# Router interleaved with the last dense block, a rearranged end, and 26 unread products on TensorE

**Profiler page.** How to read it: one execution, slowest core, us unless ns; L and a number is a source line. 1 busy time by engine, 2 the same in 40 slices (tenths; PEclk the granted TensorE clock), 3 DMA queues, 4 the chain that set the end, 5 groups by cost and what they waited for, 6 DMA issues and landing times.

```text
span 519.5 us, 6524 instructions
## 1 busy us (share of the span) xinstructions
PE 451.1 (87%) x2246; PEld 284.2 (55%) x2246; DVE 237.9 (46%) x617; ACT 143.7 (28%) x244; POOL 81.8 (16%) x82
## 2 busy tenths in 40 slices
PE   4899999999999699992789999999999998787821
PEld 3688888888888588892333334433433433233320
DVE  3736838347845744127243245336434622011196
ACT  3464336344262532654001110111111010111014
POOL 1403535002500300011111020110110011100000
PEclk9899999999999899995579999999999999899975
DMA  8523398622122139954779999999999999997624
GB/s 312 176 67 98 101 375 266 204 89 62 62 81 81 40 112 399 380 219 187 285 303 375 413 422 417 417 419 419 419 417 420 421 419 420 417 419 291 237 95 162
DMA packets 33402, 141.80 MB, mean 273 GB/s; under 512 B 5809, under 2 KB 6081, under 8 KB 21088
## 3 DMA queue, kind: packets, MB, share of 16 engines
q1 hardware_dynamic: 28224, 132.13, 64.5%
q0 software_dynamic: 4720, 9.14, 5.1%
q10 hardware_dynamic: 432, 0.19, 0.1%
HBM read 134.04 MB, written 14.68 MB: 286 GB/s over the span
## 4 chain that ended last, share of the span: by engine, by line
PE 74%; SPq 8%; DVE 8%; DMA 7%; issue 2%; ACT 1%; DVEq 0%; POOLq 0%; ACTq 0%
PE ps_bank L1713 17%; PE ps_bank L1662 11%; PE ps_bank L1664 11%; PE ps_bank L1663 11%; PE ps_bank L1741 8%; DMA sb_wgu<-in_w_expert_up 5%; SPq L637 3%; PE ps_bank L1724 3%; PE ps_bank L1546 3%; PE ps_bank L1706 3%; SPq L644 2%; SPq L634 2%; PE ps_bank L1557 2%; PE ps_bank L1628 2%; DVE sb_x L1456 1%
## 5 line engine op out<-in xcount | busy, mean ns | idle before, releaser
L1713 PE MATMUL ps_bank<-sb_wgu,sb_xsT 128*64 128x512 f32 x512 | 123.4, 622 | 10.0 <-DMA sb_wgu<-in_w_expert_up 9.1
L1713 PEld LDWEIGHTS ps_bank<-sb_wgu,sb_xsT 128*64 128x64 f32 x512 | 38.7, 142 | 77.2 <-issue 76.9
L1662 PE MATMUL ps_bank<-sb_w_hi,sb_hT_hi 128*128 128x512 f32 x176 | 71.7, 407 | 2.2 <-DVE sb_w_lo L1072 2.2
L1664 PE MATMUL ps_bank<-sb_w_hi,sb_hT_lo 128*128 128x512 f32 x176 | 69.7, 396 | 0.0
L1663 PE MATMUL ps_bank<-sb_w_lo,sb_hT_hi 128*128 128x512 f32 x176 | 69.6, 396 | 0.0
L1741 PE MATMUL ps_bank<-sb_wd,sb_actT 128*64 128x512 f32 x256 | 60.3, 613 | 9.0 <-DVE sb_actT L1417 5.1
L1072 DVE SCALAR_TENSOR_TENSOR sb_w_lo<-sb_w_raw,sb_gmix,sb_w_hi 128x512 fp32r<-128x512 f32 x44 | 38.2, 887 | 50.8 <-ACT sb_w_hi L770 50.7
L1411 DVE TENSOR_TENSOR sb_acts<-sb_silu_g,ps_bank 128x256 f32<-128x256 f32 x16 | 6.7, 421 | 117.4 <-ACT sb_silu_g L883 117.4
L770 ACT ACTIVATE sb_w_hi<-sb_w_raw,sb_gmix 128x512 fp32r<-128x512 f32 x44 | 31.4, 721 | 64.4 <-PE ps_bank L1664 38.5
L883 ACT ACTIVATE sb_silu_g<-ps_bank 128x256 f32<-128x256 f32 x16 | 6.2, 385 | 143.0 <-PE ps_bank L1713 143.0
L1007 POOL DMA_INDIRECT sb_xs<-hx_rows,sb_row_of x16 | 16.3, 1018 | 160.3 <-DVE sb_row_of L1347 141.8
(11 more groups left out here) (194 smaller groups left out, 584.8 us busy)
## 6 DMA issues: line engine op xcount, KB each, us to landing
sb_wgu<-in_w_expert_gate_up SPq DMA_DIRECT2D x32, 1024.0 KB, 16.1
sb_wgu<-in_w_expert_up SPq DMA_DIRECT2D x32, 1024.0 KB, 18.9
sb_wd<-in_w_expert_down SPq DMA_DIRECT2D x32, 1024.0 KB, 21.3
sb_w_raw<-in_w_in SPq DMA_DIRECT2D x44, 256.0 KB, 3.1
y_rows<-sb_wide SPq DMA_DIRECT2D x16, 256.0 KB, 4.1
sb_w_raw<-in_w_out SPq DMA_DIRECT2D x16, 256.0 KB, 2.7
sb_y_in<-y_rows SPq DMA_DIRECT2D x8, 512.0 KB, 7.2
sb_x<-in_x SPq DMA_DIRECT2D x4, 512.0 KB, 6.0
```

The source lines that it names most:

```text
L1662: pe.matmul(dst, high[:, k, tokens(t)], w_hi_of(g), start=first, stop=False)
L1664: ins = pe.matmul(dst, low[:, k, tokens(t)], w_hi_of(g), start=False, stop=last)
L1713: ins = pe.matmul(gate_up_bank[half, :], xsT[:, k, half], wgu[slot][:, :, k, :], start=(k == 0), stop=(k == ND - 1))
```

**Old kernel.**

| what | value |
|---|---|
| median of three runs | 518.68 us |
| profiled execution: its time / its span | 521.34 us / 519.5 us |
| TensorE busy (products) | 451.1 us, 87% of the span |
| VectorE busy | 237.9 us, 46% |
| ScalarE busy | 143.7 us, 28% |
| DMA moved | 141.80 MB, mean 273 GB/s |
| chain that ended last | TensorE 74%, SyncE's queue 8%, VectorE 8%, DMA 7% |

**Task.**

```python
x = x + concatenate([ret, sgu]) @ w_out            # 512 x 1024 @ 1024 x 1024
t = rmsnorm(x, norm_ffn_gain)
group = argmax(t @ w_router_group + b)             # one of 4 groups
sel = logits of the 8 experts of that group        # t @ w_router_expert + b
top_v, top_i = top_k(sel, 2); gates = softmax(top_v) * group_prob
for each of 32 experts:                            # 3 MB of float32 weights each
    act = silu(t @ w_gate_up[e]) * (t @ w_up[e]) * gates[e]
    y = y + act @ w_down[e]
out = rmsnorm(x + y, final_norm_gain)
```

**Change tried.** The router: in the last dense block the steps are taken tile by tile instead of all tiles in each step, for which its first four weight pieces get high and low parts of their own in ring slot 3. The transposes and the products of the router are put between these steps, and only the last of tile 3 follow the block. The choice of experts on VectorE is made tile by tile, not for four tiles at once. The scaled rows are made and stored tile by tile. The loads of expert weights move: slots 1 and 2 after all pieces of `w_out`, slot 3 after the end of the last block, slot 4 after the first gather has landed (slot 5, after it, as before).

The end: only the two last pairs, not five, go through the sums on TensorE; 14 are sent to DRAM. The last pair's gate and up weights are loaded in two halves and waited for in two, and the sums of pair 14 are put between the gate and up products of pair 15. Rows read back are added tile by tile, two tiles ahead of the last pair's sums, and squares, scale and output follow for each tile.

The products: 8 products of 128 x 512 in half precision before the first product for row numbers, 6 before the second, 12 before the transposes of the first gathered rows. They go to a bank that nobody reads.

```diff
+KEEP_BUSY = (8, 6, 12)
...
-SUMMED = NGROUP - 1
+SUMMED = 2
 SENT = NPAIR - SUMMED
...
+LATE = NSTEP - ND
+END = LATE + NT * ND
...
-        beside += [(58 + t, ("xT", t, 0)) for t in range(NT)]
-        beside += [(NSTEP - 1, ("logits", t, 0)) for t in range(2)]
-        beside += [(NSTEP, ("xT", t, 1)) for t in range(2)]
-        beside += [(NSTEP, ("logits", 0, 1)), (NSTEP, ("xT", 2, 1)), (NSTEP, ("logits", 1, 1)),
-                   (NSTEP, ("xT", 3, 1))]
-        beside += [(NSTEP, ("logits", t, half)) for t in (2, 3) for half in range(2)]
-        beside += [(NSTEP, ("ranks",))]
+        beside += [(LATE + 4 + 2 * t, ("xT", t, 0)) for t in range(NT)]
+        beside += [(LATE + 9, ("logits", 0, 0)), (LATE + 11, ("xT", 0, 1)),
+                   (LATE + 13, ("logits", 1, 0)), (LATE + 15, ("logits", 0, 1)),
+                   (LATE + 18, ("xT", 1, 1)), (LATE + 20, ("logits", 2, 0)),
+                   (LATE + 22, ("logits", 1, 1)), (LATE + 26, ("xT", 2, 1)),
+                   (LATE + 28, ("logits", 3, 0)), (LATE + 29, ("logits", 2, 1)),
+                   (END, ("xT", 3, 1)), (END, ("logits", 3, 1)), (END, ("ranks",))]
...
+            return isinstance(r, int) and GP * r + q >= SENT
...
-                if g == 57:
-                    aux.wait_read(sp, ("mT", NT - 2, 0))
-                    aux.wait_read(sp, ("mT", NT - 1, 0))
-                    gate(1, 1, s_wgu[0])
-                if g == 58:
-                    up(1, 1, s_wgu[0])
-                if g == 59:
-                    down(1, 1, s_wd[0])
-                if g == 60:
-                    gate(2, 2, s_wgu[1])
-                if g == 61:
-                    up(2, 2, s_wgu[1])
-            down(2, 2, s_wd[1])
-            gate_up(3, 3, s_wgu[1])
+            aux.wait_read(sp, ("mT", NT - 2, 0))
+            aux.wait_read(sp, ("mT", NT - 1, 0))
+            for slot in (1, 2):
+                gate_up(slot, slot, s_wgu[slot // 2])
+                down(slot, slot, s_wd[slot // 2])
...
+            def store_hx(t):
+                sp.wait_ge(s_hx, t + 1)
+                sp.dma_start(hx_rows[tokens(t), :], hx[t][:]).then_inc(s_hxout, 16)
+            for t in range(NT - 1):
+                store_hx(t)
+            main.wait_full(sp, (NB - 1, NT - 1))
+            gate(3, 3, s_wgu[1])
+            store_hx(NT - 1)
+            up(3, 3, s_wgu[1])
+            sp.wait_ge(s_hxout, 16 * NT)
             down(3, 3, s_wd[1])
-            main.wait_full(sp, (NB - 1, NT - 1))
+            sp.wait_ge(s_xs[0], 16)
             gate_up(4, 4, s_wgu[2])
             down(4, 4, s_wd[2])
-            for t in range(NT):
-                sp.wait_ge(s_hx, t + 1)
-                sp.dma_start(hx_rows[tokens(t), :], hx[:, t, :]).then_inc(s_hxout, 16)
-            sp.wait_ge(s_xs[0], 16)
...
+            sp.wait_ge(s_gu, NPAIR - GP)
+            for half in range(2):
+                for i in range(2):
+                    for m, w in ((0, w_gate), (1, w_up)):
+                        sp.dma_start(wgu[i][:, m, half_rows(half)], w[NE - 2 + i][:, half_rows(half)]
+                                     ).then_inc(s_wlast[half], 16)
+            sp.wait_ge(s_down, 2 * (NPAIR - GP))
+            for i in range(2):
+                down(i, NE - 2 + i, s_wd[0])
...
+                if t == 2:
+                    act.wait_ge(s_wlo, NSTEP)
+                if t == NT - 1:
+                    main.wait_full(act, (NB - 1, NT - 1))
+                act.wait_ge(s_rstd, t + 1)
+                act.activation(hx[t][:], x[:, t, :], ACT.Copy, scale=stat[:, 5, t:t + 1]
                                ).then_inc(s_hx, 1)
...
+            act.activation(root_again[:], eps, ACT.Sqrt)
+            for t in range(NT):
+                act.wait_ge(s_added, SUMS * (SUMMED - 1) + 2 * t + 2)
+                sum_squares(t, 2, xs[0][:])
+                act.wait_ge(s_ss, NT + t + 1)
+                deviation(2, slice(t, t + 1), stat[:, 6, t:t + 1], eps)
...
+            def route(t):
                 main.wait_full(dve, ("logits", t))
+                dve.wait_ge(s_rstd, t + 1)
                 own(dve.scalar_tensor_tensor(logit[:, t, 0:NE + G],
                                              main.bank(("logits", t))[:, 0:NE + G], rstd_of(1, t),
                                              brt[:], ALU.mult, ALU.add))
-            own.settle()
-            glog, elog = logit[:, :, NE:], logit[:, :, 0:NE].rearrange("p t (g e) -> p t g e", g=G)
+                own.settle()
...
+                dve.tensor_tensor(picked[:, t], pairs[:, t, 0], pairs[:, t, 1], ALU.add
+                                  ).then_inc(s_pick, 1)
             for t in range(NT):
-                own(dve.max(gtop[:, t, :], glog[:, t, :]))
-            own.settle()
-            for t in range(NT):
-                own(dve.max_index(gidx[:, t, :], gtop[:, t, :], glog[:, t, :]))
-            own.settle()
-            own(dve.tensor_tensor(gsel[:], along(const[:, C_I32:C_I32 + G], NT),
-                                  spread(gidx[:, :, 0], G), ALU.is_equal))
-            own.settle()
-            own(dve.tensor_tensor(emul[:], elog, spread(gsel[:], EPG), ALU.mult))
-            own.settle()
-            own(dve.tensor_reduce(slog[:], emul[:].rearrange("p t g e -> p t e g"), AX, ALU.add))
-            own.settle()
-            for t in range(NT):
-                own(dve.max(etop[:, t, :], slog[:, t, :]))
-            own.settle()
-            for t in range(NT):
-                own(dve.max_index(eidx[:, t, :], etop[:, t, :], slog[:, t, :]))
-            own.settle()
-            own(dve.scalar_tensor_tensor(eid[:], spread(gidx[:, :, 0], TOPK), float(EPG),
-                                         eidx[:, :, 0:TOPK], ALU.mult, ALU.add))
-            own.settle()
-            own(dve.tensor_tensor(pairs[:].rearrange("p t k e -> p (t k) e"),
-                                  along(const[:, C_I32:C_I32 + NE], NT * TOPK),
-                                  spread(eid[:].rearrange("p t k -> p (t k)"), NE), ALU.is_equal))
-            own.settle()
-            dve.tensor_tensor(picked[:], pairs[:, :, 0], pairs[:, :, 1], ALU.add
-                              ).then_inc(s_pick, 1)
+                residual(1, t)
+                if 0 < t < NT - 1:
+                    route(t - 1)
+                if t == NT - 1:
+                    route(NT - 2)
+                rstd(1, slice(t, t + 1), 1 + t + 1).then_inc(s_rstd, 1)
+            route(NT - 1)
...
+            def gate_pair(n):
+                if n:
+                    dve.wait_ge(s_sum, SUMS * n)
                 spreading(P, s_spread)
+                if n:
+                    add_back(0)
+                    add_back(1)
                 for c in range(2):
-                    after(dve, s_yhi, r, 2, sums_before(r, q), c + 1)
+                    dve.wait_ge(s_yhi, 2 * n + c + 1)
                     gated_low(c, P, s_ylo)
...
+            def add_last(t):
+                dve.wait_ge(s_back, TOPK * t + TOPK)
+                for c in range(2):
+                    dve.wait_ge(s_sum, SUMS * (SUMMED - 1) + 2 * t + c + 1)
+                    add(2 * t + c, s_added, last_sum_bank, True)
+            def finished(t):
+                rstd(2, slice(t, t + 1), 1 + NT + t + 1).then_inc(s_rstd2, 1)
+                dve.wait_ge(s_rstd2, t + 1)
+                dve.scalar_tensor_tensor(outrow[:, t, :], x[:, t, :], rstd_of(2, t), gain_row[:],
+                                         ALU.mult, ALU.mult).then_inc(s_out, 1)
...
+            add_last(0)
+            add_last(1)
+            add_back(2)
+            add_last(2)
+            finished(0)
+            add_back(3)
+            add_last(3)
+            for t in range(1, NT):
+                finished(t)
...
+            for turn in range(LATE, END + 1):
+                if turn < END:
+                    t, k = divmod(turn - LATE, ND)
+                    step(LATE + k, (t,))
+                while todo and todo[0][0] == turn:
                     do(todo.pop(0)[1])
...
+                last = isinstance(r, int) and GP * r + q == NPAIR - 1
+                if last:
+                    pe.wait_ge(s_wlast[0], 64)
+                else:
+                    at_least(pe, s_wgu[q % GP], r, 64, 64 * (q // GP + 1))
                 def between(k):
+                    if last and k == 3:
+                        pe.wait_ge(s_wlast[1], 64)
+                    if last and k >= 4:
+                        pair_sum(0, 2 * (k - 4))
+                        pair_sum(0, 2 * (k - 4) + 1)
                     if k == 1 and comes(r, q + 3) and (not isinstance(r, int) or r + q):
                         pair_rows(r, q + 3)
-                    if 3 <= k < 3 + EARLY_SUMS // 2 and before_by_sums(r, q):
-                        for i in (2 * (k - 3), 2 * (k - 3) + 1):
-                            pair_sum(r, q - 1, i)
...
+            def keep_busy(n):
+                for _ in range(n):
```

(191 more changed lines are left out.)

38 lines of the change are left out of this document (10 added, 28 removed).

**Estimate beforehand.** It took a serial chain around router and first gather, then the expert weight stream at 419 GB/s, to bound the kernel. The span was summed as 519.5 - 6 - 5 = 508.5 us, a little less as median: 508 us, between 501 and 515.

**Effect.** The kernel now needs 1.0% more time.

The changed kernel takes 524.99 us (median of four runs, 520.39 to 527.51), the kernel before 518.60 us. The ratio is 1.0104, 95% interval 1.0066 to 1.0143: about 1% slower. Run again beside the kernel before on another occasion it was 524.46 against 519.59 us, ratio 1.0085 (1.0054 to 1.0115).

A forecast was written before the change was run, and what follows sets the result against it.

The forecast's parts named there:

- The first gather starts some 1 us earlier: Router: waits and part of the choice on VectorE are saved, so the first gather starts some 1 us earlier.
- the moved transposes and products lengthen the dense block: Last dense block: about 9 us of the router's transposes and products move into it, and it ends that much later.
- TensorE held busy needs 7.0 us for the first gate and up products, not 9.4: First pair: held busy, TensorE needs about 7.0 us for gate and up products, not 9.40 at a clock of 0.57.
- The stream starts earlier, so its last weights land 3 us earlier: Expert weights: stream starts near 248.5 us, not 262; some 95 MB at 419 GB/s land near 476, 3 us earlier.
- The last down product ends near 487 us: End: half the last gate and up products precede the down weights; the last down product ends near 487, not 493.4 us.
- The tail takes 21 us, not 26: After the last down product: half the adding is off the path, sums, squares and outputs overlap by tile; some 21 us, not 26.
- Fewer sums give TensorE slack, at no cost: Expert pairs: without the three removed sums TensorE has slack beside the DMA; no separate time cost was put on it.
- The rival, 522 us: Whole kernel: half-clock products delay row sums, late slot 4 and 5 loads starve the stream, more sends crowd it; slower 0.03.

**Why the prediction was wrong.**

The forecast was 508 us and faster; measured were 525.0 and, on a second occasion, 524.5 us, about 1% slower. The larger part of the loss lies in the router's part of the change. With the router interleaved and the loads moved, without the unread products and without the new end, the kernel took 522.04 us against 519.59 (ratio 1.0044, 1.0014 to 1.0075); with the products too, 522.22 against 519.02 (1.0067, 1.0045 to 1.0089). The products alone, with the loads where they were, made it faster: 517.45 against 519.59 us (0.9962, 0.9937 to 0.9986). The new end alone took 519.71 against 519.02 us, an interval that holds 1.

The main cause is the order of the weight loads, as far as the traces show it: the change moves the load of slot 3 (of six) from the last dense block to its end, and that of slot 4 from that end to behind the first gather. The stream of expert weights, which sets the pace from there on, does not get those bytes back. From 180 to 300 us the DMA engines move 37.7 MB with the products and the old order, and 35.9 MB with the products, the interleaved router and the moved loads. TensorE is equally far in both until pair 8 (364.62 and 364.52 us); then the second waits for weights, and starts pair 14 at 461.42 us, the first at 457.00 us. No run moves the loads without the interleaved router, which itself needs slot 3 for pieces of `w_out`; that the loads and not the interleaving cost the time rests on these waits. And part of the loss stays open: the executions traced with the interleaved router and the old end, 519.19 us without the products and 518.88 us with them, are the quickest of their kernels, and they start pair 14 at 461.52 and 461.42 us, no later than the kernel before does when the 2.0 us are taken off by which its dense part was slow when traced (463.37 us). What makes their typical execution 3 us longer no trace shows.

In a typical execution of the whole change (524.58 us) pair 14 starts at 467.36 us, 6.0 us later than in the kernel before reckoned so; from there to the end of the last down product it takes 32.4 us, not 30.0, and the tail 23.0 us, not 26.1. That is 5.3 us together.

**The first gather starts some 1 us earlier: right.** In two executions of equal dense parts it starts at 245.47 us with the old router and at 244.43 us with the interleaved one. The prediction's point that the moved transposes and products lengthen the dense block by what they took behind it held: the block ends at 230.58 us and not at 223.47.

**TensorE held busy needs 7.0 us for the first gate and up products, not 9.4: right.** They took 7.09 us. The 8 products ahead of the first row sums ran at half clock, 3.41 us in the changed kernel, and in the old order they stretched the time from the router's last products to the first row sums from 3.44 to 3.85 us: a cost of 0.4 us. The Trainium skill, "TensorE: Matmul & The Clock Gate", Part 1, states for back-to-back products of 512 columns 426.7 ns from start to start at 1.2 GHz; the trace agrees, 3.41 us for 8.

**The stream starts earlier, so its last weights land 3 us earlier: the step that failed.** It set the two fewer experts loaded ahead (6.3 MB) against a start at 248.5 us instead of 262. The start came: in the changed kernel the gather lands at 246.70 us and the next load is issued at 246.71. The gain did not: pair 14's products, which wait for the stream, start no earlier than before in the quickest executions without the new end, and 6.0 us later in a typical one of the whole change. Two things were wrong in the step:

- The comparison. A computed landing of the last down weights (476 us) was set against a landing of the last gate and up weights read from the trace of the kernel before (478.8 us), and no such sum was made for the kernel before. Start against start, 13.5 us are less than the 15.0 us that 6.3 MB take at 419 GB/s. What the change could gain was only what the kernel before loses behind its own start (276 GB/s from 260 to 270 us).
- What an earlier gate product frees. In the old order the load of the seventh expert waits for the first gate and up products, so 2.9 us saved there start the stream earlier. In the new order slots 4 and 5 are still being loaded when those products end (9.3 us after the gather's landing, or 3.9 MB of 6.3 at 419 GB/s), so their end brings nothing forward: from 180 to 300 us the kernel moves 35.8 to 35.9 MB with the moved loads, with the products or without, against 37.7 MB with the products and the old order. The difference, 1.9 MB at 419 GB/s, is 4.5 us, and pair 14 starts 4.4 us later.

So the gain of the products and of the router's shorter chain, both seen at the first gather and the first pair, is lost behind a stream that is late for another reason. Loading slot 4 ahead of the gather did not mend it (524.33 us): the gather then took 8.98 us and not 4.59.

**The last down product ends near 487 us: wrong by 8 us in the quickest execution and by 13 us in a typical one (494.86 and 499.76 us).** This is the largest miss in the sum, and it holds that of the stream. The sum took the landing of the last pair as the event that sets it, and let half of that pair's products run before. In the quickest trace the last wait for weights is that for pair 14, which starts at 465.24 us; then TensorE works 29.6 us to 494.86 us, with pair 14 itself (12.7 us), and the sums of pair 14 among the products of pair 15. The time from pair 15's start to the end of its last down product grew from 14.4 to 16.9 us. No run loads the last pair whole in the new order, so what its two halves gain was not measured; on the chain no wait for pair 15 is left that they could shorten.

**The tail takes 21 us, not 26: half right.** It took 23.7 us, and 23.0 in the typical execution. The adding of two tiles (4.87 us) stands ahead of the low parts of the last result on VectorE, and TensorE waits 2.52 us there; and the last tiles are still added, scaled and written one after the other on VectorE.

**Fewer sums give TensorE slack, at no cost: mostly right.** The slack came: from 300 to 400 us TensorE is busy 84.91 us, before 95.93. The end alone took 519.71 against 519.02 us, an interval that holds 1. Pair 14 started 1.65 us later. Four more results are sent ahead of pair 14, and three sends in all are 0.58 MB in the page's totals (9.72 against 9.14 MB on the gather and send queue), so four are some 0.8 MB, an estimate, or 1.8 us at 419 GB/s; the shorter tail gives this back. In the whole change pair 14 starts at 465.24 us against 461.42 without the new end, both quickest executions, 3.8 us later, of which those bytes are about half; what the rest is was not tried apart.

**The rival, 522 us, was nearer.** It named three things (products at half clock, late loads of slots 4 and 5, more rows sent), and slower had a chance of 0.03. The late loads are what the traces bear out most; slot 5 was loaded behind the gather before too, so of the two it is slot 4's, and slot 3's besides. The rows sent add some 1.8 us ahead of pair 14, and the products at half clock cost 0.4 us, though in the old order all 26 together gained 2.1.

**What to carry to other kernels.**

When a stretch is bound by a stream of loads, count bytes, not starts: the sum of what the DMA engines move up to a fixed point, from the end of the stage that the change leaves alone, tells whether a reordering gained or only moved the idle time. Ask of each load what releases it; a faster engine shortens the run only if it is the releaser. Set a landing against the same landing, and a sum for the changed kernel against the same sum for the kernel before. Before two spans are compared, hold each profiled execution against its median and the untouched stages against each other: here 2.0 us in a stage that nobody changed, and traces of quickest executions, hid a loss of 1%.

**What was not expected of the hardware.**

- An indirect gather of up to 512 KB took 4.59 us with little beside it and 8.98 us beside a queued load of 3 MB.
- TensorE's clock differs between executions in a stage whose code is the same: 0.98 or 1.00 from 20 to 60 us, with the dense part 2.0 us longer.
- With TensorE waiting 3.51 us for weights ahead of pair 14, the gate and up products took 9.87 us; in another execution of the same kernel, after a wait of 1.83 us, 7.09 us. The spans are 522.8 and 518.6 us; 2.1 us of their difference stand before these products and 2.8 in them, and the rest of the run gives some back:

```profile
465.24 7.09 PE L1771 MATMUL ps_bank<-sb_wgu,sb_xsT 128*64 128x512 f32 x32 [1.83 <-DMA sb_wgu<-in_w_expert_up]
```

```profile
467.36 9.87 PE L1771 MATMUL ps_bank<-sb_wgu,sb_xsT 128*64 128x512 f32 x32 [3.51 <-DMA sb_wgu<-in_w_expert_up]
```
